# A planner of engine order with two times per operation, handovers by engine, and a shared port

## What was changed

The planner gets, for each operation, a time after which its engine is free again (`gap`) and a time after which its result is there (`took`), from a table `COST`, where it had one time. A handover to another engine costs a time by the engine that receives it (`HAND`), where it was 0.35 us for all; matmuls carry 0.165 us until their result is there, where it was 0.15. Operations of GpSimd, and those of VectorE that are listed in `PORT`, can't start before the one ahead of them in either list has left the port. The weights of the score are as they were. No operation, lane, dependency or wait is changed.

```diff
@@ -81,58 +81,58 @@
 
 class Plan:
 
-
-
-
-
     BANKS = {"proj": (0,), "A": (1,), "S": (0, 1), "scan": (2,), "conv": (2,)}
-
-    def __init__(self, margin):
-        self.free = {e: 0.0 for e in ("pe", "act", "dve", "pool", "sp", "dma")}
+    HAND = {"pe": 0.145, "act": 0.095, "dve": 0.105, "pool": 0.14, "sp": 0.1, "dma": 0.0}
+    OWN = 0.09
+    LOAD = 1.294
+
+    def __init__(self, table_weight, chain_weight):
+        self.table_weight, self.chain_weight = table_weight, chain_weight
+        self.free = {e: 0.0 for e in self.HAND}
+        self.port = 0.0
         self.end = {}
-        self.margin = margin
         self.table = None
         self.order = []
         self.reader = [None] * 3
         self.bank, self.prior = {}, {}
 
     def begin(self, step):
-        eng, key, us, after, table, reader = step
+        eng, key, _, _, after, _, reader, port = step
         t = self.free[eng] if eng != "dma" else 0.0
         for k in after:
             if k not in self.end:
                 return None
             e, d = self.end[k]
-            t = max(t, d + (0.05 if e == eng else self.margin))
+            t = max(t, d + (self.OWN if e == eng else self.HAND[eng]))
         if reader:
             empty = min(self.empty(b) for b in self.BANKS[key[0]])
             if empty == math.inf:
                 return None
             t = max(t, empty)
-        return t
+        return max(t, self.port) if port else t
 
     def empty(self, b):
         if self.reader[b] is None:
             return 0.0
-        return self.end[self.reader[b]][1] + self.margin if self.reader[b] in self.end else math.inf
+        return self.end[self.reader[b]][1] + self.HAND["pe"] if self.reader[b] in self.end else math.inf
 
     @staticmethod
     def behind(lanes):
 
         steps = {s[1]: s for lane in lanes for s in lane}
         after = {k: [] for k in steps}
-        left = {k: len(s[3]) for k, s in steps.items()}
+        left = {k: len(s[4]) for k, s in steps.items()}
         for lane in lanes:
             keys = [s[1] for s in lane]
             for a, b in zip(keys, keys[1:]):
                 after[a].append(b)
                 left[b] += 1
-            holds = [s for s in lane if s[5]]
+            holds = [s for s in lane if s[6]]
             for a, b in zip(holds, holds[1:]):
-                after[a[5]].append(b[1])
+                after[a[6]].append(b[1])
                 left[b[1]] += 1
         for k, s in steps.items():
-            for a in s[3]:
+            for a in s[4]:
                 after[a].append(k)
         done = [k for k in steps if not left[k]]
         for k in done:
@@ -143,7 +143,7 @@
         assert len(done) == len(steps), [k for k in steps if left[k]][:20]
         chain = {}
         for k in reversed(done):
-            chain[k] = steps[k][2] + 0.3 + max([chain[b] for b in after[k]], default=0.0)
+            chain[k] = steps[k][2] + 0.25 + max([chain[b] for b in after[k]], default=0.0)
         return chain
 
     def run(self, tasks):
@@ -161,32 +161,58 @@
                     t = self.begin(lane[0])
                     if t is None:
                         continue
-                    eng, table = lane[0][0], lane[0][4]
-                    load = 1.3 if eng == "act" and table is not None and table != self.table else 0.0
-                    score = t + 0.6 * load - 0.03 * chain[lane[0][1]]
+                    eng, table = lane[0][0], lane[0][5]
+                    load = self.LOAD if eng == "act" and table is not None and table != self.table else 0.0
+                    score = t + self.table_weight * load - self.chain_weight * chain[lane[0][1]]
                     if best is None or score < best[0]:
                         best = (score, t, load, lane)
             assert best is not None, [lane[0] for lane in lanes if lane]
             _, t, load, lane = best
-            eng, key, us, after, _, reader = lane.popleft()
+            eng, key, gap, took, _, table, reader, port = lane.popleft()
             if reader:
                 b = min(self.BANKS[key[0]], key=self.empty)
                 self.bank[key], self.prior[key] = b, self.reader[b]
                 self.reader[b] = reader
             if load:
-                us += load
                 self.table = table
-            self.free[eng] = t + us
-            self.end[key] = (eng, t + us + (0.15 if eng == "pe" else 0.0))
+            if port:
+                self.port = t + gap
+            self.free[eng] = t + load + gap
+            self.end[key] = (eng, t + load + took)
             if eng != "dma":
                 self.order.append((eng,) + key)
         return self.order
 
 
+COST = {
+    "pe": {"pa": 0.862, "pb": 0.862, "sp": 0.82, "sq": 0.2, "trk": 0.226, "trv": 0.226, "ex": 0.318, "mk": 0.216, "kk": 0.23, "kq": 0.23, "w": 0.226,
+           "vn": 0.113, "upd": 0.057, "o": 0.113, "ss": 0.432, "rw": 1.9, "nm": 0.1, "og": 0.45, "pl": 0.12, "dd": 0.24, "dd0": 0.12, "dd6": 0.12},
+    "act": {"silu": (0.947, 1.057), "sqk": (0.946, 1.06), "sqq": (0.946, 1.06), "ev": (0.478, 0.6), "vs": (1.0, 1.13), "e": (1.0, 1.13), "eg": (0.494, 0.6),
+            "nw": (0.478, 0.6), "y": (0.158, 0.28), "sq": (0.477, 0.6), "ln": (0.57, 0.69), "rs": (0.52, 0.63), "h": (0.477, 0.6), "z": (0.478, 0.6),
+            "T6": (0.264, 0.37), "P": (0.264, 0.395), "lnk": (0.24, 0.27)},
+    "dve": {"t1": (1.196, 1.28), "t2": (1.196, 1.28), "t3": (1.196, 1.28), "S": (0.258, 0.344), "Sb": (0.136, 0.22), "c": (0.6, 0.686), "b": (0.6, 0.686),
+            "at": (0.6, 0.68), "u": (0.6, 0.68), "kg": (0.598, 0.68), "kd": (0.598, 0.68), "t": (0.66, 0.743), "D0": (0.333, 0.436), "D": (0.33, 0.42),
+            "T": (0.33, 0.42), "sa": (0.62, 0.7)},
+    "pool": {"t0": (1.07, 1.12), "init": (1.11, 1.23), "qg": (1.034, 1.084), "xo": (1.215, 1.264), "m": (1.031, 1.083)},
+}
+PORT = {"pool": ("t0", "init", "qg", "xo", "m", "sc", "cf", "km", "C", "eg", "so2", "xb", "pr"), "dve": ("t1", "t2", "t3", "Sb", "D0")}
+
+
 def head_order():
 
     def st(eng, key, us, *after, table=None, reader=None):
-        return (eng, key, us, after, table, reader)
+        name = key[2]
+        costs = COST.get(eng, {})
+        if key[0] == "S" and name[:2] not in ("og", "sa", "rw", "nm"):
+            cost = (0.8 * us, us)
+        else:
+            cost = costs.get(name, costs.get(name.rstrip("0123456789"), (0.9 * us, us)))
+        if eng == "pe":
+            cost = cost if isinstance(cost, float) else us
+            cost = (cost, cost + 0.165)
+        elif eng in ("sp", "dma"):
+            cost = (us, us)
+        return (eng, key, *cost, after, table, reader, name in PORT.get(eng, ()) and (eng == "pool" or key[0] in ("conv", "A", "scan", "prep")))
 
     JS = (1, 0, 2, 3)
 
@@ -389,7 +415,7 @@
             yield st("pool", ("out", G, "xo"), 1.3, ("out", G, "rs"))
             yield st("sp", ("out", G, "st"), 0.1, ("out", G, "xo"))
 
-    plan = Plan(0.35)
+    plan = Plan(0.6, 0.03)
     order = plan.run([scans(), outs(), preps(0), preps(1), conv(1), conv(0), conv(2), factors(), projs(), sample_convs(), branch_a(), samples(),
                      sample_products(), first_block()])
     return order, plan.bank, plan.prior
```

## The computation

```python
def mixer_layer(x, c, ...):
    h = rmsnorm(x, norm_pre) * (1.0 + scale[:, None]) + shift[:, None]
    proj = h @ w_in                                   # 10256 columns
    hA, cA, bA, zA, qkv, zB, beta_raw, alpha_raw, gA, gB = jnp.split(proj, offs, axis=-1)
    a_conv, new_buf_a = causal_dwconv(cA * hA, buf_a, conv_a_w)            # 3 taps
    yA = ((bA * a_conv) * jax.nn.silu(zA)) @ w_out_a
    qkv_c, new_buf_b = causal_dwconv(qkv, buf_b, conv_b_w)                 # 4 taps
    qkv_c = jax.nn.silu(qkv_c)
    q, k, v = ...                                     # q, k l2-normalised, 8 heads of 128
    o, S = gated_delta_chunked(q, k, v, beta, g, s0)  # triangular solve per chunk, then a scan
    o = rmsnorm(o, onorm_w) * jax.nn.silu(zB)
    yB = o @ w_out_b
    merged = jax.nn.sigmoid(gA) * yA + jax.nn.sigmoid(gB) * yB
    post = rmsnorm(merged @ w_o, norm_post)
    return x + gate[:, None] * post, new_buf_a, new_buf_b, S
```

## The kernel as it stood

| | before |
|---|---|
| measured time, median of 3 runs | 1517.4 us (1516.95 to 1517.49) |
| profiled execution, span of the slowest core | 1517.7 us |
| spans of the cores | 1498.0 to 1517.7 us |
| instructions | 29192 |
| TensorE busy (matmul) | 1148.8 us, 76% |
| VectorE busy | 811.2 us, 53% |
| ScalarE busy | 816.7 us, 54% |
| GpSimd busy | 461.3 us, 30% |
| table loads of ScalarE | 163, 209.1 us |

### Profiler output for the unedited kernel

How to read it: one execution, slowest core, us unless ns; L and a number is a source line. 1 busy time by engine, 2 the same in 40 slices (tenths; PEclk the granted TensorE clock), 3 DMA queues, 4 the chain that set the end, 5 groups by cost and what they waited for, 6 DMA issues and landing times. The chain is left out here.

```text
span 1517.7 us, 29192 instructions; the slowest of 8 cores (1498.0 to 1517.7 us)
## 1 busy us (share of the span) xinstructions
PE 1148.8 (76%) x8890; PEld 635.9 (42%) x9032; DVE 811.2 (53%) x1483; ACT 816.7 (54%) x1672; POOL 461.3 (30%) x722
## 2 busy tenths in 40 slices
PE   1322235888878788789899798988887199999997
PEld 1122212444444444445555554554555045444443
DVE  0133352767766767676766867757855011333335
ACT  1034421877876787866667776675755021433342
POOL 1000002343432343363455263455435111111110
PEclk9955556999999899899999999898987599999999
DMA  7622106021021021021232223031228961122113
GB/s 143 116 88 79 57 2 108 21 45 26 15 48 26 12 52 26 15 48 26 73 74 54 71 48 81 12 78 33 61 67 134 197 149 57 60 86 93 56 56 139
DMA packets 59941, 99.81 MB, mean 66 GB/s; under 512 B 13816, under 2 KB 39960, under 8 KB 56208
## 3 DMA queue, kind: packets, MB, share of 16 engines
q0 software_dynamic: 10352, 33.97, 13.8%
q1 hardware_dynamic: 49440, 63.98, 13.5%
HBM read 105.24 MB, written 27.11 MB: 87 GB/s over the span
## 5 line engine op out<-in xcount | busy, mean ns | idle before, releaser
L1333 PE MATMUL ps_B<-sb_hT,sb_arena 128*128 128x512 bf16 x960 | 264.3, 399 | 26.2 <-ACT sb_arena L1501 5.8
L1271 PE MATMUL ps_B<-sb_hT,sb_wt 128*128 128x512 bf16 x989 | 262.8, 392 | 25.0 <-DMA sb_wt<-w_head 13.7
L63 ACT ACT_TABLE_LOAD x163 | 209.1, 1283 | 50.2 <-PE ps_B L1834 28.2
L1627 DVE SCALAR_TENSOR_TENSOR sb_arena<-sb_arena,sb_vecs 128x1024 f32<-128x1024 f32 x144 | 204.1, 1418 | 35.1 <-POOL sb_arena L1088 31.9
L1834 PE MATMUL ps_B<-sb_hT,sb_arena 128*128 128x512 bf16 (+1 forms) x627 | 126.5, 341 | 29.2 <-PEq L989 26.1
L1577 ACT ACTIVATE sb_arena<-ps_B 128x256 bf16<-128x256 f32 x224 | 87.2, 395 | 111.5 <-PE ps_B L1380 110.8
L1271 PEld LDWEIGHTS ps_B<-sb_hT,sb_wt 128*128 128x128 bf16 x1024 | 91.4, 99 | 111.7 <-issue 38.4
L1333 PEld LDWEIGHTS ps_B<-sb_hT,sb_arena 128*128 128x128 bf16 x1024 | 90.5, 101 | 104.3 <-issue 38.9
L1889 DVE TENSOR_TENSOR sb_arena<-ps_B,sb_arena 128x512 f32<-128x512 f32 (+1 forms) x66 | 44.8, 678 | 156.9 <-PE ps_B L1834 156.9
L1685 DVE CAST_PREDICATED sb_arena<-sb_mkb,ps_B 128x256 bf16<-128x256 uint16 x160 | 69.0, 431 | 88.4 <-PE ps_B L1390 87.8
L1866 ACT ACTIVATE sb_arena<-ps_B 128x512 bf16<-128x512 f32 (+1 forms) x66 | 38.8, 587 | 127.9 <-PE ps_B L1834 127.8
(11 more groups left out here) (268 smaller groups left out, 2363.2 us busy)
## 6 DMA issues: line engine op xcount, KB each, us to landing
sb_arena<-xp SPq DMA_DIRECT2D x32, 512.0 KB, 3.9
sb_wt<-w_head POOLq DMA_DIRECT2D x8, 1024.0 KB, 8.9
sb_arena<-w_bra POOLq DMA_DIRECT2D x32, 256.0 KB, 4.7
S_s<-sb_arena SPq DMA_DIRECT2D x8, 1024.0 KB, 5.4
y_p<-sb_arena SPq DMA_DIRECT2D x16, 512.0 KB, 2.9
sb_wt<-ada_w POOLq DMA_DIRECT2D x6, 1024.0 KB, 12.2
za_scratch<-sb_arena SPq DMA_DIRECT2D x32, 128.0 KB, 2.2
xbs_scratch<-sb_arena SPq DMA_DIRECT2D x32, 128.0 KB, 2.0
```

The source lines that it names most:

```text
L63: self.act.preload_act_table_set(self.SETS[name])
L1271: ins = pe.matmul(out=B[0][:, :], lhsT=wt[:, k, j * 128:(j + 1) * 128], rhs=hT[:, k, t0:t0 + 512], start=(k == 0), stop=(k == 7))
L1333: ins = pe.matmul(out=B[1][:, :], lhsT=wA[:, j, k, :], rhs=hT[:, k, t0:t0 + 512], start=(k == 0), stop=(k == 7))
L1627: d_c[j].up(dve.scalar_tensor_tensor(out=acc, in0=pres[j][:, t:t + HW], scalar=vecs[:, V_CB + t * 24 + ch:V_CB + t * 24 + ch + 1], in1=acc ...
```

## On the chip

New time over old: 0.9425, so faster.

The kernel takes 1430.3 us, median of 4 runs (1429.5 to 1436.2), where it took 1517.4: a ratio of 0.9425, 95% interval 0.9409 to 0.9441. The profiled execution spans 1434.6 us on its slowest core. In some executions the cores of one die were granted a lower clock and took some per cent longer; every median and ratio here leaves those out.

A forecast was written before the change was run, and what follows sets the result against it. The prediction took TensorE to limit the heads, busy 680.7 of 800 us, with idle time from the planner's order. It summed 1517.4 - 12 + 2 = 1507.4 us, predicting 1507 us, between 1482 and 1528.

The forecast's parts named there:

- ScalarE's table loads stay as they are, but for a few loads more or less: In the heads, ScalarE's table loads were to stay, but for a few more or less at 1.28 us each.
- TensorE's idle time in the heads is what an order can win: From 300 to 1100 us TensorE idles 119 of 800 us; the gain was to be a part of that.
- The forecast's only term of gain: The new order takes a tenth of TensorE's idle time in the heads away: 12 us.
- The clock's share: The granted clock, 0.91 to 0.98 in the heads, could give a few us more where TensorE pauses less.
- It makes the plan's times more like the trace's: Planned times approach measured ones: predicated cast 0.42 us against 0.43, copy of P 0.395 against 0.395.
- The handovers: Planned TensorE to VectorE falls from 0.50 to 0.27 us, back from 0.35 to 0.145; a chain level from 2.9 to 2.0.
- chains with too little slack: Chains of the heads that now start with too little slack cost 2 us of the gain.
- case against: Without slack in-order engines block, the port delays taps; idle time grows by a tenth, 1529 us; chance of slower 0.28.
- the port delays taps needlessly: Part of the case against: the port, taken as exclusive, delays the convolution's taps needlessly; no size of its own.

## Looking back

### Why the prediction missed

The forecast was 1507 us, within 1482 to 1528, faster; measured were 1430.3 us. The direction held, the size and the cause did not. That the direction held was luck: what the forecast credited, times and handovers nearer to the trace, made the kernel slower, and a repair that it did not see made it faster.

- **The main cause of the outcome was in the diff and I did not see it.** The planner had noted, after each table load, the table of whatever lane it had looked at last, and not that of the operation it took. The change unpacks the operation with its table and so repairs this in passing. With that one name corrected in the planner before, and nothing else, the kernel takes 1405.1 us instead of 1517.4. With the whole change except that name it takes 1558.5 us. The gain of 87 us is that of the slip removed, -112 us, and about +25 us from all that the change is named for (taken in the other order, +41 us for that and -128 us for the slip).
- **"ScalarE's table loads stay as they are, but for a few loads more or less" is the step that failed.** The prediction gave them no term in its sum. They went from 163 to 113, and in the heads from 134 to 84. 52 loads added to the order after cost 64 us, 42 added to the order of the corrected table 30 us: 1.24 and 0.72 us each, of 1.283 us length. ScalarE was busy 573 of the 800 us from 300 to 1100, so its load count looked unimportant; but its copies sit inside the dependency chain of each preparation and of the scan, and a load ahead of one of them delays the next matmul. With the order kept and only the loads added, TensorE's waits for ScalarE in the heads rose from 32 to 81 us in the first of these runs and from 22 to 51 us in the second. The Trainium skill's page "ScalarE: Activation LUTs", section "What ACT_TABLE_LOAD costs", states about 1283 ns for the load and about 1380 ns more of drain, 2.66 us for a switch. For the load the trace agrees, 1283 ns; the drain it doesn't show, and the measurement decides. On the timeline of the kernel before (start us, us) the activation ahead of a load ends at 601.17 us and the one behind it begins 0.02 us after the load's end:

```profile
600.79 0.38 ACT L1577 ACTIVATE sb_arena<-ps_B 128x256 bf16<-128x256 f32 x1
601.18 1.28 ACT L63 ACT_TABLE_LOAD   x1
602.48 0.60 ACT L1563 ACTIVATE sb_arena<-ps_B 128x512 f32<-128x512 f32 x1
```

- **The mere number of loads is not the whole mechanism.** With 161 loads in the corrected planner's order, against 163 before, the kernel took 1435.4 us, still 82 us under before. The larger part, by estimate 57 to 80 us of 112 (what is left when 44 loads are taken at 1.24 or at 0.72 us), is the order: the plan no longer reserves ScalarE for 241 loads of which the trace before shows 134. At nearly the same number of loads TensorE's waits for VectorE in the heads were 69 us in the kernel before and 32 us in that run. A plan that believes an engine to be busy when it is free orders all other engines around a delay that does not happen; whether that came from the time reserved or from the part of a load in each operation's score was not separated.
- **That TensorE's idle time in the heads is what an order can win was right**, and so was the place: 935 us of heads became 853, with TensorE's idle time from 300 to 1100 us down from 119 to 59 us. The forecast's only term of gain, a tenth of that idle time or 12 us, was mis-sized: it measured 60 us, half (50 if the missing records of before are all taken as work). That tenth came from no row: it was a guess at how well the order fitted.
- **The clock's share, left open as "a few us", is of the order of 10 us.** In the heads TensorE's busy time fell from 792 to 782 us at a mean granted clock of 0.94 for 0.92, and with the table corrected alone to 765 us at 0.95. For the kernel after that is some 10 us, up to 13 more by the missing records.
- **"It makes the plan's times more like the trace's" was not borne out by the times that it named.** The old plan had the predicated cast at 0.43 and the copy of P at 0.39 us, where 0.430 and 0.395 were measured; the new one has 0.42 and 0.395. For the tap the old 1.45 us is nearer to the measured 1.418 than the new 1.28, which leaves the rest to waits for the port. Of the three only the copy of P came nearer to the trace, by 0.005 us.
- **The handovers were credited and blamed for nothing.** The prediction counted on their new values for a part of the gain, took 2 us back for chains with too little slack, and made them a cause of the loss in its case against (no slack, 1529 us). With the handovers of before put back the kernel took 1429.6 us against 1430.3, ratios 0.942 and 0.9425.
- **Nothing shows that the port delays taps needlessly**, as the case against had it. Without the port in the plan the kernel took 1442.2 us, 12 us more by the medians, with overlapping intervals; VectorE's tap then took 1462 ns in the mean instead of 1363.
- **The case against, a kernel made slower by these parts, did describe something real**, though for another reason: the parts that the change is named for do make the kernel slower, 1558.5 us beside 1517.4 where the slip stays, and 1430.3 beside 1405.1 where it is gone. As the handovers are neutral and the port rather helps, the table of times is what is left, with the two smaller constants that changed beside it (what a step adds to the length of a chain, the time behind a matmul); none of them was tried by itself, so which of them orders worse, and why, stays open.

### What to carry to other kernels

When a diff touches a planner, read its bookkeeping as code, line by line, before weighing its constants: one variable of the wrong scope was worth more than all the tuned times. Compare what a plan believes with what the trace shows, by counts that need no timing: 241 loads reserved and 134 issued in the heads would have given the slip away. And when a change has a named purpose and a repair in it, run the repair alone; here it is 25 us faster than the change.

### What the runs showed of the hardware

The cast of the scan's state is one of the shortest operations of VectorE, and one of the longest. The line of all its instances in the kernel after (ns: shortest, median, longest), then a stretch of the timeline (start us, us, engine, line):

```profile
L1730 DVE CAST sb_arena<-sb_arena x128: 210/224/3660, 363.1 to 1106.8; 128x128 bf16<-128x128 f32 x128
```

```profile
762.66 3.60 POOL L1150 TENSOR_TENSOR sb_arena<-sb_arena,sb_eg_bc 128x2048 f32<-128x2048 f32 x1
762.69 3.66 DVE L1730 CAST sb_arena<-sb_arena 128x128 bf16<-128x128 f32 x1
...
766.61 0.22 PE L1432 MATMUL ps_B<-sb_arena 128*128 128x128 bf16 x1 [2.29 <-DVE sb_arena L1730]
```

The cast began 0.03 us behind a multiplication of GpSimd and ended 0.09 us behind its end (766.26 and 766.35), 3.66 us for work whose median is 0.224; TensorE idled 2.29 us for it, and the scan stood. It did not share, it waited. The other long ones agree: twelve of the 128 casts took over 0.9 us, each began while an operation of GpSimd was running, and each ended 0.08 to 0.14 us after that operation's end. The multiplication itself was not stretched: all eight of its kind took 3.60 or 3.61 us. The Trainium skill's page "SBUF — State Buffer", section "SBUF: two separate sides", calls the pair of ports that VectorE and GpSimd share an exclusive lock, which the loser waits for through the whole instruction. The trace agrees, with 3.66 us beside 3.60 and those twelve ends. Not every operation of VectorE is stopped. The update of the state ahead of the cast, which reads PSUM and SBUF, never took longer than 350 ns:

```profile
L1723 DVE SCALAR_TENSOR_TENSOR sb_arena<-sb_arena,sb_egl,ps_B x120: 332/347/350, 366.2 to 1106.3; 128x128 f32<-128x128 f32 x120
```

I had not expected either that the kernel pays 0.72 to 1.24 us for each added instruction of 1.28 us on an engine that was busy 571 of 800 us (ScalarE in the kernel after) and that is not the one that limits the stage.
